# FoX scores issued head by head between row tiles of weight products, and the branch products in another order

## The edit

The six small products of one FoX head become a function `fox_head`, and `tm` is split so that one row tile of a chunk (12 products) can be issued alone. The four heads of a group were issued in a row; now one row tile of `mqb`, `gate0a`, `gate2a` or `gate2b` stands between two heads. The FoX transposes (`fox_weights`) and values (`fox_values`) come one chunk later or more, `gate3` and `gate4` move ahead of the memory attention, and its seven steps hold one `a` or `b` chunk each at most, none in the last. The branch order becomes br10, br11, br20, br21 instead of br10, br20, br11, br21, and the transposes of the first half of `mg` come behind br21. ScalarE's and VectorE's programs follow.

```diff
@@ TensorE
-            tm("mqb", X, 4, 8, (0, 1))
-            def fox_scores(g):
-                for h4 in range(4):
...
-                m.then_inc(S["fx_s"], 1)
+            def fox_head(g, h4):
...
+                if h4 == 3:
+                    m.then_inc(S["fx_s"], 1)
...
+            tm_tile("mqb", X, 4, 8, 0, 0)
...
-            fox_scores(0)
+            fox_head(0, 0)
+            tm_tile("mqb", X, 4, 8, 1, 1)
+            fox_head(0, 1)
             pe.wait_ge(*at("fv_act", 1))
-            tm("gate0a", X, 0, 8, (2, 3), ("f_cc", 1))
+            tm_tile("gate0a", X, 0, 8, 2, 0)
+            fox_head(0, 2)
+            pe.wait_ge(*at("f_cc", 1))
+            tm_tile("gate0a", X, 0, 8, 3, 1)
+            fox_head(0, 3)
             tm("gate0b", X, 4, 8, (2, 3))
-            fox_weights(0)
             pe.wait_ge(*at("mq_dve", 1))
             tm("gate1a", X, 0, 8, (0, 1), ("mq_act", 1))
+            fox_weights(0)
+            tm("gate1b", X, 4, 8, (0, 1))
             fox_values(0)
+            pe.wait_ge(S["gate"], 1)
+            tm_tile("gate2a", X, 0, 8, 2, 0)
             pe.wait_ge(S["yb_lo"], 1)
-            fox_scores(1)
-            tm("gate1b", X, 4, 8, (0, 1))
-            pe.wait_ge(S["gate"], 1)
-            tm("gate2a", X, 0, 8, (2, 3), ("gate", 2))
+            fox_head(1, 0)
+            pe.wait_ge(S["gate"], 2)
+            tm_tile("gate2a", X, 0, 8, 3, 1)
+            fox_head(1, 1)
+            tm_tile("gate2b", X, 4, 8, 2, 0)
+            fox_head(1, 2)
+            tm_tile("gate2b", X, 4, 8, 3, 1)
+            fox_head(1, 3)
+            pe.wait_ge(S["gate"], 3)
+            tm("gate3a", X, 0, 8, (0, 1), ("gate", 4))
+            tm("gate3b", X, 4, 8, (0, 1))
             fox_weights(1)
-            tm("gate2b", X, 4, 8, (2, 3))
+            pe.wait_ge(S["gate"], 5)
+            tm("gate4a", X, 0, 8, (2, 3), ("gate", 6))
             fox_values(1)
             turn(mk, 4, "mk_n", (1, 2), (6, 7), "mkT_T")
+            tm("gate4b", X, 4, 8, (2, 3))
             pe.wait_ge(S["yb_lo"], 2)
             turn(mq, 4, "mq_n", (1, 2), (4, 5), "mqT_T")
...
-            pe.wait_ge(S["mg0"], 4)
-            tm("br20a", Yc, 0, 4, (1, 3), ("mt", 2))
             pe.wait_ge(S["mg0"], 3)
-            tm("br11a", Yb, 0, 4, (0, 2), ("mt", 1))
-            turn(mg[:, :, 0:512], 4, "mg", (3, 4), (4, 5, 6, 7), "mT_T", own=True)
+            tm("br11a", Yb, 0, 4, (0, 1), ("mg0", 4))
+            pe.wait_ge(S["mt"], 1)
+            tm("br20a", Yc, 0, 4, (2, 3), ("mt", 2))
             pe.wait_ge(S["mt"], 3)
-            tm("br21a", Yc, 0, 4, (1, 3), ("mt", 4))
+            tm("br21a", Yc, 0, 4, (0, 1), ("mt", 4))
+            turn(mg[:, :, 0:512], 4, "mg", (5, 6), (4, 5, 6, 7), "mT_T", own=True)
             Xm = Rows(XTh, XTl, S["mT_lo"], [k + 1 for k in range(8)])
-            pe.wait_ge(S["mt"], 5)
-            out_chunk("mo", 0, Xm, ("mt", 6))
+            pe.wait_ge(S["mt"], 7)
+            out_chunk("mo", 0, Xm, ("mt", 5))
             turn(mg[:, :, 512:1024], 4, "mg", (7, 8), (4, 5, 6, 7), "mT_T", own=True)
@@ VectorE
+            past("br11a")
+            next_branch("br11a", 3, (0, 1), 1)
             past("br20a")
-            next_branch("br20a", 4, (1, 3), 1)
-            past("br11a")
-            next_branch("br11a", 3, (0, 2), 2)
+            next_branch("br20a", 4, (2, 3), 2)
             for k in range(4):
                 rest(XTh[:, k, :], XTl[:, k, :], 4 + k, 0, 1.0, "mT_hi", k + 1, "mT_lo")
             past("br21a")
-            next_branch("br21a", 5, (1, 3), 3)
+            next_branch("br21a", 5, (0, 1), 3)
@@ ScalarE
             past("br11a")
+            past("br20a")
             for k in range(4):
                 turned(XTh[:, k, :], 4 + k, 0, "mT_T", k + 1, "mT_hi")
             past("mo0")
```

More of the change, by code:

```diff
@@ L260, in build_program @@
         for name, nm, c in (("br00", "w_br_hgrn_2", 0), ("br01", "w_br_hgrn_2", 512), ("br10", "w_br_fox_2", 0),
-                            ("br20", "w_br_mem_2", 0), ("br11", "w_br_fox_2", 512), ("br21", "w_br_mem_2", 512)):
+                            ("br11", "w_br_fox_2", 512), ("br20", "w_br_mem_2", 0), ("br21", "w_br_mem_2", 512)):
             tm_block(name, I[nm][0], c)
@@ L380, in tm, with tm_tile @@
                 for t in range(NT):
-                    o = ps[:, banks[t], :]
-                    r = slice(128 * t, 128 * t + 128)
                     if t and second:
                         pe.wait_ge(*at(*second))
[L385 to L397, removed]
-                    if not t:
-                        m.then_inc(S["tm_first"], 1)
+                    tm_tile(name, X, k0, K, banks[t], t)
+            def tm_tile(name, X, k0, K, bank, t):
+                o = ps[:, bank, :]
+                r = slice(128 * t, 128 * t + 128)
+                for i, p in enumerate(C[name].pieces):
+                    if not t:
+                        pe.wait_ge(S["w_lo"], p.n + 1)
+                    for k in range(2):
+                        g = k0 + 2 * i + k
+                        if X.met <= g:
+                            pe.wait_ge(X.sem, X.need[g])
+                            X.met = g + 1
+                        pe.matmul(o, X.h[:, g, r], p.hi[:, k, :], start=g == 0, stop=False)
+                        pe.matmul(o, X.h[:, g, r], p.lo[:, k, :], start=False, stop=False)
+                        m = pe.matmul(o, X.l[:, g, r], p.hi[:, k, :], start=False, stop=g == K - 1)
+                    if t:
+                        m.then_inc(S["w_used"], 1)
+                if not t:
+                    m.then_inc(S["tm_first"], 1)
             def gate_rows(name, X, bank, m, n):
@@ L853, in tensor_program @@
             turn(fk, 4, "fk_n", (1, 2), (4, 5), "fkT_T")
-            tm("mqb", X, 4, 8, (0, 1))
-            def fox_scores(g):
-                for h4 in range(4):
[L859 to L866, removed]
+            def fox_head(g, h4):
+                h, b = 4 * g + h4, 4 + h4
+                r = slice(64 * (h % 2), 64 * (h % 2) + 64)
+                sel = ident[0:8, h:h + 1].to_broadcast([8, 128])
+                pe.matmul(ps[:, b, 0:128], identb[:, :], mRow[:, :], start=True, stop=False, skip_group_check=True)
+                pe.matmul(ps[:, b, 256:384], identb[:, :], mRow[:, :], start=False, stop=False, skip_group_check=True)
+                pe.matmul(ps[:, b, 0:128], sel, fl[:, 0:128], start=False, stop=False, skip_group_check=True)
+                pe.matmul(ps[:, b, 128:384], sel, fl, start=False, stop=False, skip_group_check=True)
+                pe.matmul(ps[:, b, 0:128], fqT[r, h // 2, 0:128], fkT[r, h // 2, 0:128], start=False, stop=False,
+                          skip_group_check=True)
+                m = pe.matmul(ps[:, b, 128:384], fqT[r, h // 2, 128:256], fkT[r, h // 2, :], start=False, stop=True,
                               skip_group_check=True)
-                    m = pe.matmul(ps[:, b, 128:384], fqT[r, h // 2, 128:256], fkT[r, h // 2, :], start=False, stop=True,
-                                  skip_group_check=True)
-                m.then_inc(S["fx_s"], 1)
+                if h4 == 3:
+                    m.then_inc(S["fx_s"], 1)
             def fox_weights(g):
@@ L921, in tensor_program @@
                 if i == 1:
[L922 to L929, removed]
                     pe.wait_ge(S["gate"], 7)
                     tm("gate5a", X, 0, 8, (0, 1), ("gate", 8))
+                if i == 2:
                     tm("gate5b", X, 4, 8, (0, 1))
-                if i == 4:
+                if i == 3:
                     pe.wait_ge(S["gate"], 9)
                     tm("br00a", Ya, 0, 4, (2, 3), ("gate", 10))
-                if i == 5:
+                if i == 4:
                     pe.wait_ge(S["gate"], 11)
                     tm("br01a", Ya, 0, 4, (0, 1), ("gate", 12))
-                if i == 6:
+                if i == 5:
                     pe.wait_ge(S["mg0"], 1)
@@ L955, in tensor_program @@
                     outputs(2, i - 3, mv, 1)
-            pe.wait_ge(S["mg0"], 4)
-            tm("br20a", Yc, 0, 4, (1, 3), ("mt", 2))
             pe.wait_ge(S["mg0"], 3)
-            tm("br11a", Yb, 0, 4, (0, 2), ("mt", 1))
-            turn(mg[:, :, 0:512], 4, "mg", (3, 4), (4, 5, 6, 7), "mT_T", own=True)
+            tm("br11a", Yb, 0, 4, (0, 1), ("mg0", 4))
+            pe.wait_ge(S["mt"], 1)
+            tm("br20a", Yc, 0, 4, (2, 3), ("mt", 2))
             pe.wait_ge(S["mt"], 3)
-            tm("br21a", Yc, 0, 4, (1, 3), ("mt", 4))
+            tm("br21a", Yc, 0, 4, (0, 1), ("mt", 4))
+            turn(mg[:, :, 0:512], 4, "mg", (5, 6), (4, 5, 6, 7), "mT_T", own=True)
             Xm = Rows(XTh, XTl, S["mT_lo"], [k + 1 for k in range(8)])
-            pe.wait_ge(S["mt"], 5)
-            out_chunk("mo", 0, Xm, ("mt", 6))
+            pe.wait_ge(S["mt"], 7)
+            out_chunk("mo", 0, Xm, ("mt", 5))
             turn(mg[:, :, 512:1024], 4, "mg", (7, 8), (4, 5, 6, 7), "mT_T", own=True)
```

(67 more changed lines are left out.)

## The program it belongs to

```python
# _fox_mixer, 8 heads of 64, in two blocks of 128 queries
s = (jnp.einsum('bhqd,bhkd->bhqk', qh[:, :, lo:hi], kh[:, :, :hi]) * scale
     + Fc[:, :, lo:hi, None] - Fc[:, :, None, :hi])
p = jax.nn.softmax(jnp.where(mask, s, -jnp.inf), axis=-1)
outs.append(jnp.einsum('bhqk,bhkd->bhqd', p, vh[:, :, :hi]))

# _memory_mixer, 4 heads of 128
s = jnp.einsum('bthd,bmhd->bhtm', qh, kh) * (MEM_DH ** -0.5)
p = jax.nn.softmax(s, axis=-1)
return jnp.einsum('bhtm,bmhd->bthd', p, vh).reshape(B, T, MEM_WIDTH)
```

## Where the time went without the edit

| | before |
|---|---|
| median time | 1389.76 us |
| profiled execution, its own time | 1391.61 us |
| its span | 1389.9 us |
| TensorE busy | 1346.4 us (97%) |
| VectorE busy | 787.9 us (57%) |
| ScalarE busy | 710.6 us (51%) |
| GpSimd busy | 106.4 us (8%) |
| mean granted TensorE clock | 0.980 |
| chain that ended last | PE 87%, DVE 6%, ACT 4% |

### Its profile

One profiled execution on the slowest core, in us unless ns is written; L12 is line 12 of the kernel. 1 busy time (PEld: TensorE's weight loads), 2 busy tenths in 40 slices (PEclk: granted clock), 3 DMA queues, 4 the chain that ended last, 5 costly groups with the idle time before them and its releaser, 6 DMA issues.

```text
span 1389.9 us, 19780 instructions
## 1 busy us (share of the span) xinstructions
PE 1346.4 (97%) x8409; PEld 1202.7 (87%) x8409; DVE 787.9 (57%) x924; ACT 710.6 (51%) x966; POOL 106.4 (8%) x173
## 2 busy tenths in 40 slices
PE   7999999999999999999999999999999999899998
PEld 6879898999998888779899999898776888799997
DVE  4456664655455644366564554657863566566665
ACT  4545544544444676755454444555544564455443
POOL 7000100100000100020100000101310002000000
PEclk9999999999999999999999999999988999999999
DMA  8644553555555543244365555543432444455552
GB/s 266 193 151 152 176 173 122 166 182 182 183 186 195 164 152 121 91 152 152 104 194 187 182 182 183 182 151 123 153 94 91 164 166 162 133 188 185 182 182 91
DMA packets 154793, 223.76 MB, mean 161 GB/s; under 512 B 6056, under 2 KB 106564, under 8 KB 154705
## 3 DMA queue, kind: packets, MB, share of 16 engines
q1 hardware_dynamic: 152912, 218.18, 47.9%
q0 software_dynamic: 1664, 4.27, 1.0%
q10 hardware_dynamic: 128, 0.05, 0.0%
HBM read 221.44 MB, written 1.05 MB: 160 GB/s over the span
## 4 chain that ended last, share of the span: by engine, by line
PE 87%; DVE 6%; ACT 4%; issue 1%; DMA 1%; POOL 0%; SPq 0%; DVEq 0%; ACTq 0%
PE ps L373 14%; PE ps L375 14%; PE ps L374 14%; PE ps L393 8%; PE ps L395 8%; PE ps L394 8%; PE ps L520 4%; PE ps L521 4%; PE ps L522 4%; DVE wlo L1468 2%; PE ps L418 2%; ACT whi L989 2%; PE ps L445 1%; PE ps L657 1%; PE ps L466 1%
## 5 line engine op out<-in xcount | busy, mean ns | idle before, releaser
L1468 DVE TENSOR_TENSOR wlo<-raw,whi 128x1024 fp32r<-128x1024 f32 x412 | 501.7, 1231 | 411.2 <-ACT whi L989 407.8
L989 ACT ACTIVATE whi<-raw 128x1024 fp32r<-128x1024 f32 x412 | 428.9, 1053 | 436.2 <-PE ps L375 269.3
L373 PE MATMUL ps<-RR,whi 128*128 128x256 f32 x1568 | 448.5, 286 | 13.4 <-DVE RR L1498 9.7
L375 PE MATMUL ps<-RR,wlo 128*128 128x256 f32 x1568 | 445.9, 284 | 0.0
L374 PE MATMUL ps<-RR,whi 128*128 128x256 f32 x1568 | 445.7, 284 | 0.0
L373 PEld LDWEIGHTS ps<-RR,whi 128*128 128x128 f32 x1568 | 303.2, 193 | 17.9 <-DVE RR L1498 10.8
L374 PEld LDWEIGHTS ps<-RR,whi 128*128 128x128 f32 x1568 | 303.2, 193 | 1.1
L375 PEld LDWEIGHTS ps<-RR,wlo 128*128 128x128 f32 x1568 | 302.9, 193 | 0.0
L393 PE MATMUL ps<-whi,RR 128*128 128x512 f32 x592 | 238.2, 402 | 0.9 <-DVE RR L1551 0.4
L395 PE MATMUL ps<-whi,RR 128*128 128x512 f32 x592 | 232.7, 393 | 0.0
L394 PE MATMUL ps<-wlo,RR 128*128 128x512 f32 x592 | 232.5, 393 | 0.0
(11 more groups left out here) (309 smaller groups left out, 1054.9 us busy)
## 6 DMA issues: line engine op xcount, KB each, us to landing
raw<-in_ffn_w_gate_up SPq DMA_DIRECT2D x44, 1024.0 KB, 5.1
raw<-in_ffn_w_down SPq DMA_DIRECT2D x33, 1024.0 KB, 4.9
raw<-in_w_in SPq DMA_DIRECT2D x28, 1024.0 KB, 5.0
raw<-in_ffn_w_up SPq DMA_DIRECT2D x22, 1024.0 KB, 5.1
raw<-in_xa_w_kv SPq DMA_DIRECT2D x16, 1024.0 KB, 5.2
raw<-in_ml_w_in SPq DMA_DIRECT2D x12, 1024.0 KB, 5.4
raw<-in_sb_w_qkv SPq DMA_DIRECT2D x12, 1024.0 KB, 5.2
raw<-in_xa_w_q SPq DMA_DIRECT2D x8, 1024.0 KB, 5.2
```

The costliest lines, as they stand in the source:

```text
L373: pe.matmul(o, p.hi[:, k, :], X.h[:, k, :], start=k == 0, stop=False)
L375: m = pe.matmul(o, p.lo[:, k, :], X.h[:, k, :], start=False, stop=k == 7)
L989: act.activation(p.hi, p.raw, ACT.Copy).then_inc(S["w_hi"], 1)
L1468: dve.tensor_tensor(p.lo, p.raw, p.hi.bitcast(F32), ALU.subtract).then_inc(S["w_lo"], 1)
```

## A guess before measuring

TensorE was taken to bound the stage, losing clock under the FoX heads. Sum: 1389.8 - 13 (clock) - 2.3 (waits) + 5 (idle) + 2.3 (restart) + 0.7 (memory step) = 1382.5 us, range 1376.5 to 1390.

## Measured

Run time stayed within half a per cent, down by 0.32%.

The kernel after the change takes 1385.22 us (median of six runs, 1384.33 to 1385.79), against 1389.81 us (median of six, 1388.37 to 1391.26) for the kernel before. That is 4.6 us less; the ratio is 0.9968 with a 95% interval of 0.9955 to 0.9981.

A forecast was written before the change was run, and what follows sets the result against it.

The forecast's parts named there:

- The clock holds if a row tile stands between two heads: In both FoX head groups: clock holds at 2.4 GHz, bringing back 13 us of 13.6 us lost clock.
- The waits of 1.5 and 0.8 us for the FoX outputs vanish: TensorE's waits for FoX outputs: later values and transposes hide them, saving 2.3 us.
- The last step of the memory attention, without its chunk, costs 0.7 us: Last memory attention step: having lost its chunk, it adds 0.7 us.
- TensorE idle for about 5 us ahead of `mo0`: Before mo0: uncovered transposes, and TensorE waits for VectorE to free br21's bank, adding about 5 us.
- A slow restart of 2.3 us: After the idle time before mo0: TensorE restarts at a low clock, adding 2.3 us.
- The three costs: End of branch sums and memory attention: idle time 5 us, slow restart 2.3 us, last memory step 0.7 us.
- The rival with the chance of 0.12: FoX heads alternating with tiles: still too light, clock falls as before, only the bubble is new; 1395.5 us, chance 0.12.

## Afterwards

### Why the prediction was right in its direction, and which of its terms were off

The main cause of the measured gain is TensorE's clock. In the kernel before, it fell to 1.2 GHz in both groups of four FoX heads (granted clock 0.77 and 0.89 over two stretches of 40 us, though TensorE was busy for 38.5 and 39.2 us of them); with a row tile of dense products between two heads it is 1.00 in both. With the heads put back in a row and all else kept as changed, the kernel took 1396.05 us against 1385.22 us, and the clock fell again in both groups. That single edit is worth 10.8 us, more than twice the 4.6 us that the whole change gained.

What the change gave back lies in the new branch order: TensorE idles 4.9 us ahead of `mo0`, the first chunk of the product with `w_out`, and starts again at the lower clock. With the old branch order alone restored, the kernel took 1378.98 us, 6.2 us less. With the order kept and only VectorE's multiply of br21 put ahead of its other work, it took 1379.73 us, 5.5 us less.

The sizes are read from these lines. In the kernel before, the starts of the four heads of the first group, dense products at the low clock and then at the full clock, and the start and end of the slow stretch in the second group (start us, duration us, engine, line):

```profile
1017.86 0.23 PE L862 MATMUL ps<-mRow,identb 128*128 128x128 bf16 x1
1019.78 0.23 PE L862 MATMUL ps<-mRow,identb 128*128 128x128 bf16 x1
1022.21 0.29 PE L862 MATMUL ps<-mRow,identb 128*128 128x128 bf16 x1
1025.68 0.29 PE L862 MATMUL ps<-mRow,identb 128*128 128x128 bf16 x1
1033.59 0.63 PE L394 MATMUL ps<-wlo,RR 128*128 128x512 f32 x1
1034.02 0.63 PE L395 MATMUL ps<-whi,RR 128*128 128x512 f32 x1
1036.68 0.39 PE L393 MATMUL ps<-whi,RR 128*128 128x512 f32 x1
1036.90 0.39 PE L394 MATMUL ps<-wlo,RR 128*128 128x512 f32 x1
...
1055.21 1.02 PE L865 MATMUL ps<-ar,ident 8*128 8x256 f32 x2
1068.69 0.49 PE L393 MATMUL ps<-whi,RR 128*128 128x512 f32 x1
```

In the kernel after, a tile between two heads, and the first product of `mo0` and the first one at full clock:

```profile
1016.98 0.50 PE L397 MATMUL ps<-whi,RR 128*128 128x512 f32 x1
1019.83 0.23 PE L864 MATMUL ps<-mRow,identb 128*128 128x128 bf16 x1
...
1156.57 0.80 PE L397 MATMUL ps<-whi,RR 128*128 128x512 f32 x1 [4.91 <-DVE ar L2012]
1159.62 0.40 PE L398 MATMUL ps<-wlo,RR 128*128 128x512 f32 x1
```

Point by point, by the two traces:

- The clock holds if a row tile stands between two heads: right. The size was too large. The prediction took 13 us, the lost share of the clock. In the kernel before the slow stretches ran from about 1021.2 to 1034.4 and from 1055.3 to 1068.7 us. Products did not get twice as slow at half the clock. A product of 512 columns follows the last one after 0.427 us instead of 0.227 us, a factor of 1.88; a head takes 3.47 us (1022.21 to 1025.68) instead of 1.92 us (1017.86 to 1019.78), 1.81. The heads' 8.0 + 9.4 us of slow time cost 7.8 us by this, and the dense 5.3 + 4.0 us cost 4.3 us: 12.1 us. The Trainium skill, on the page TensorE: Matmul & The Clock Gate, section "Wait — 56ns, not 53.3ns?", has products of 512 columns start N ÷ 1.2 GHz apart at the low clock and N ÷ 2.4 GHz plus a fixed few nanoseconds at the high one, 426.7 and 215.7 ns. The trace agrees at the low clock; at the high one it shows 227 ns, 11 ns more than the page has.
- A term that the prediction left out: each switch between a head and a tile costs a little. A tile behind a head takes 2.85 us to the next head (1016.98 to 1019.83 in the kernel after), twelve products in a stream 12 x 0.227 = 2.73 us. With six more switches that is 0.7 us.
- The waits of 1.5 and 0.8 us for the FoX outputs vanish: right, and 0.2 us more.
- The last step of the memory attention, without its chunk, costs 0.7 us: right in kind, 1.5 us in fact. The wait ends with VectorE's rest (the low part of the output) of head 2, because the output bank is shared by all heads and VectorE first formed two low pieces.
- TensorE idle for about 5 us ahead of `mo0`, because VectorE reaches the multiply of br21 last: right, 4.9 us, in the order that was foreseen.
- A slow restart of 2.3 us behind it: right in kind, 1.4 us in fact. The clock fell during the idle time and rose after some seven products of `mo0` (1156.6 to 1159.5 us), 7 x 0.2 us.

These sum to -12.1 + 0.7 - 2.5 + 1.5 + 4.9 + 1.4 = -6.1 us, against the -6.35 us of this stage between the traces. The term that was off most in size is the clock: 13 us stood for what is 11.4 us net of the switches. The three costs came out at 7.8 us together where 8.0 us were taken, but by luck: the restart was 0.9 us too high and the memory step 0.8 us too low. The rival with the chance of 0.12, a clock that falls in spite of the tiles, did not come true in the profiled run, nor do the runs suggest it (1384.33 to 1385.79 us).

The forecast of 1382.5 us is 2.7 us below the measured 1385.22 us, and most of this lies outside the terms. The trace from which the prediction took them is of an execution of 1391.61 us, while its sum starts from the median, 1389.8 us. Thirteen further runs of the kernel before fall into two groups: six of 1391.55 to 1391.98 us with a mean granted clock of 0.980, and seven of 1388.91 to 1390.31 us with 0.982 to 0.984. The profiled execution, with 0.980, is like the first group and lost more clock than those of the second. It was 1.8 us above its median, which is most of the 2 us by which the traces differ more than the medians. Where the other executions lose less clock is open, as only one has a trace.

### What to carry to other kernels

Read the granted clock beside the busy share: a run of small products (few rows, few columns) can keep TensorE busy for every microsecond and still bring its clock to half. Cut such a run and put dense products between the parts. Here two groups of four heads in a row cost 10.8 us together against single heads, and groups cut into pairs still 3.1 us; single heads between tiles showed no fall of the clock. When products are reordered, look at the other engines' programs too: which of their steps frees the bank that TensorE needs next, and put it ahead of work that nobody waits for yet.

Take the terms of a sum and the time that it starts from out of the same execution, or allow for the difference: here it was 1.8 us of a gain of 4.6 us.

### What the runs showed of the hardware

The clock fell with no idle time of TensorE: with the heads put back in a row, and no idle time ahead of either group, it was busy for 3.00 of 3.00 us in each window, at a granted clock of 0.72, 0.50, 0.50 in the first group. In the kernel before, the clock fell 3.4 us after the start of the first head of the first group and 2.5 us after that of the second group, ahead of which TensorE had done small products for 1.6 us and idled for 1.5 us. It stayed low for over 13 us each time, 4.0 to 5.3 us of it under dense products. The Trainium skill says on the page TensorE: Matmul & The Clock Gate, section "What's actually happening", that the gate is set by how busy the engine has been. Here the busy time that the profile counts did not decide it: it was 3.00 of 3.00 us both with the heads in a row, where the clock fell, and with tiles between them, where it held. The runs do not separate which property of the heads' products matters, their few rows, their few columns or their types.

With two heads in a row, eight of ten runs took 1387.16 to 1389.05 us and two took 1392.07 and 1393.39 us, at a lower mean clock (0.984 and 0.982 against 0.986 to 0.988). The three kernels with single heads between tiles spread over 1.5 us or less, in six, four and four runs. So an arrangement that loses the clock only in some places also made the time of this kernel less steady.
